# Router logits with the tokens on the moving side, filler matmuls in the routing, and a later clear of the accumulator

### What is the reference?

```
def moe_swiglu(h, router, wg, wu, wd):
    logits = jnp.einsum('bnd,de->bne', h, router).astype(jnp.float32)
    top_v, top_i = lax.top_k(logits, TOP_K)
    probs = jax.nn.softmax(top_v, axis=-1)
    gates = jnp.sum(jax.nn.one_hot(top_i, N_EXPERTS, dtype=jnp.float32) * probs[..., None], axis=-2).astype(h.dtype)
    y = jnp.zeros_like(h)
    for e in range(N_EXPERTS):
        y = y + gates[..., e:e + 1] * swiglu(h, wg[e], wu[e], wd[e])
    return y
...
        hx2 = rms_norm(x, ffn_pre[l]) * (1.0 + sc2) + sh2
        x = x + g2 * rms_norm(channel_mixer(hx2, l, *ffn_params), ffn_post[l])
```

### What was edited?

The router weights (8 columns) become the stationary operand and the 256 tokens the moving one, so eight matmuls of 256 columns take the place of sixteen of 8 columns. The logits come out as 8 x 256, are copied to `lg_rows` and turned back by two transposes into one bank. The logits use bank 0 alone. `keep_busy(2)` adds two matmuls of 256 columns, whose result nothing reads, ahead of the wait for the selection, and again ahead of the first gather. The four clears of `acc` move from ahead of `gathered_lo(0)` to behind `first_job_lo(1)`, with a wait for them.

```diff
-    for t in range(2):
-        add(("logit", t), t)
-    for i in range(2):
-        add(("h2", i), 2 + i)
+    add("logits", 0)
+    add(("h2", 0), 2)
+    add("logits_turned", 1)
+    add(("h2", 1), 3)
     add("rank", 1)
...
             eng.wait_ge(sem("route_in"), 48)
-            banks = [mi_of(("logit", t)) for t in range(2)]
-            for bank, free, full, before_ in banks:
-                eng.wait_ge(free, before_)
+            bank = tile("logits")
             for k in range(KT):
                 eng.wait_ge(sem("hm_ready"), k + 1)
-                for t in range(2):
-                    ins = eng.matmul(banks[t][0][:, 0:NE], HM[:, k, t * P:(t + 1) * P], rw[:, k, :],
-                                     start=(k == 0), stop=(k == KT - 1))
-                    if k == KT - 1:
-                        filled(ins)
+                ins = eng.matmul(bank[0:NE, 0:S], rw[:, k, :], HM[:, k, :], start=(k == 0), stop=(k == KT - 1))
+            filled(ins)
...
-            for i in range(2):
-                turn_tokens(i)
+            def keep_busy(n):
+
+                for _ in range(n):
+                    eng.matmul(pj[0][:, 0:S], ones_d[:], R[:, 0, 0:S], start=True, stop=True)
+
+            turn_tokens(0)
+            b, _, before_ = MISC["logits"]
+            eng.wait_ge(mi_free[b], before_ + 1)
+            bank = tile("logits_turned")
+            for t in range(2):
+                ins = eng.transpose(bank[:, t * NE:(t + 1) * NE], lg_rows[:, t * P:(t + 1) * P], ident[0:NE, 0:NE])
+            filled(ins)
+            turn_tokens(1)
+            keep_busy(2)
             eng.wait_ge(sem("sel_ready"), 1)
             bank = tile("rank")
...
             for i in range(2, 4):
                 turn_tokens(i)
             assert told[0] == MISC_N
+            keep_busy(2)
...
+            bank, free = full_tile("logits")
+            eng.tensor_copy(lg_rows[:], bank[0:NE, 0:S]).then_inc(free, 1)
+            bank, free = full_tile("logits_turned")
+            eng.tensor_copy(lg[:].rearrange("p t e -> p (t e)"), bank[:, 0:2 * NE]).then_inc(free, 1)
+            eng.wait_ge(free, MISC["logits_turned"][2] + 1)
             for t in range(2):
-                bank, free = full_tile(("logit", t))
-                eng.tensor_copy(lg[:, t, :], bank[:, 0:NE]).then_inc(free, 1)
-            for t in range(2):
-                eng.wait_ge(mi_free[MISC[("logit", t)][0]], MISC[("logit", t)][2] + 1)
                 dve.mark(eng.max(top_v[:, t, :], lg[:, t, :]))
...
-            for r in range(4):
-                eng.memset(acc[:, r % 2, r // 2 * 512:(r // 2 + 1) * 512], 0.0).then_inc(sem("acc_done"), 1)
...
             gathered_lo(0)
             first_job_lo(1)
+            for r in range(4):
+                eng.memset(acc[:, r % 2, r // 2 * 512:(r // 2 + 1) * 512], 0.0).then_inc(sem("acc_done"), 1)
+            eng.wait_ge(sem("acc_done"), 4)
             finish(1, (5,))
```

More of the change, by code:

```diff
@@ L370, in trunk_kernel @@
         lg = route("lg", [P, 2, NE], F32)
+        lg_rows = route("lg_rows", [NE, S], F32)
         top_v = route("top_v", [P, 2, 8], F32)
```

### What does the profiler show before the change?

How to read it: one execution, slowest core, us unless ns; L and a number is a source line. 1 busy time by engine, 2 the same in 40 slices (tenths; PEclk the granted TensorE clock), 3 DMA queues, 4 the chain that set the end, 5 groups by cost and what they waited for, 6 DMA issues and landing times.

```text
span 2279.9 us, 30562 instructions
## 1 busy us (share of the span) xinstructions
PE 2218.4 (97%) x11090; PEld 1825.9 (80%) x11090; DVE 1537.9 (67%) x1470; ACT 1270.6 (56%) x1344; POOL 63.5 (3%) x80
## 2 busy tenths in 40 slices
PE   7999999999999989998899999999999999999997
PEld 4788877578888858898688888888888888888886
DVE  4247545443332243675488888888898998888888
ACT  4333353442322245344467777777777777777776
POOL 0600000000000004000000000000000000000000
PEclk9999999999999999999899999999999999999999
DMA  8432336723332263345799999999999999999997
GB/s 297 163 110 83 107 134 217 277 74 102 102 111 92 94 222 123 100 134 178 246 310 369 346 363 345 364 346 362 346 363 361 348 367 339 371 339 366 343 366 270
DMA packets 438826, 567.07 MB, mean 249 GB/s; under 512 B 15264, under 2 KB 376288, under 8 KB 438496
## 3 DMA queue, kind: packets, MB, share of 16 engines
q1 hardware_dynamic: 432656, 556.49, 71.9%
q10 hardware_dynamic: 5632, 6.93, 0.9%
q0 software_dynamic: 464, 2.63, 0.4%
HBM read 558.64 MB, written 7.34 MB: 248 GB/s over the span
## 4 chain that ended last, share of the span: by engine, by line
PE 51%; DVE 1%; ACT 0%; issue 0%; DVEq 0%; ACTq 0%
PE pj L711 16%; PE pj L713 15%; PE pj L712 15%; PE mi L1026 1%; PE mi L1080 1%; PE mi L1036 0%; PE mi L1037 0%; PE mi L996 0%; PE mi L727 0%; PE mi L833 0%; ACT Y L1159 0%; PE mi L1045 0%; PE mi L1006 0%; DVE w_lo L1582 0%; DVE fin L2105 0%
## 5 line engine op out<-in xcount | busy, mean ns | idle before, releaser
L2066 DVE TENSOR_TENSOR mw_lo<-raw_m,mw_hi 128x2048 fp32r<-128x2048 f32 x378 | 865.6, 2292 | 113.7 <-ACT mw_hi L1159 105.3
L1159 ACT ACTIVATE mw_hi<-raw_m 128x2048 fp32r<-128x2048 f32 x380 | 727.3, 1916 | 170.1 <-PE pj L713 170.1
L1582 DVE TENSOR_TENSOR w_lo<-raw,w_hi 128x1024 fp32r<-128x1024 f32 (+1 forms) x180 | 220.1, 1224 | 379.3 <-ACT w_hi L1159 378.9
L711 PE MATMUL pj<-mw_hi,xg_hi 128*128 128x512 f32 x1008 | 393.0, 390 | 1.3 <-DVE xg_lo L2040 1.3
L713 PE MATMUL pj<-mw_hi,xg_lo 128*128 128x512 f32 x1008 | 393.2, 390 | 0.0
L712 PE MATMUL pj<-mw_lo,xg_hi 128*128 128x512 f32 x1008 | 392.9, 390 | 0.0
L711 PE MATMUL pj<-h_hi,w_hi 128*128 128x512 f32 (+1 forms) x928 | 348.1, 375 | 9.3 <-DVE h_lo L1710 9.3
L712 PE MATMUL pj<-h_lo,w_hi 128*128 128x512 f32 (+1 forms) x928 | 340.7, 367 | 0.0
L713 PE MATMUL pj<-h_hi,w_lo 128*128 128x512 f32 (+1 forms) x928 | 340.5, 367 | 0.0
L1159 ACT ACTIVATE w_hi<-raw 128x1024 fp32r<-128x1024 f32 (+1 forms) x180 | 188.5, 1048 | 250.6 <-PE pj L713 191.2
L711 PEld LDWEIGHTS pj<-mw_hi,xg_hi 128*128 128x128 f32 x1008 | 189.6, 188 | 41.1 <-issue 1.5
(11 more groups left out here) (260 smaller groups left out, 2474.2 us busy)
## 6 DMA issues: line engine op xcount, KB each, us to landing
raw_m<-in_moe_w_gate SPq DMA_DIRECT2D x258, 512.0 KB, 4.8
raw_m<-in_moe_w_up SPq DMA_DIRECT2D x258, 512.0 KB, 5.8
raw_m<-in_moe_w_down SPq DMA_DIRECT2D x126, 1024.0 KB
raw<-in_w_in SPq DMA_DIRECT2D x40, 1024.0 KB
ada_z<-in_ada_w SPq DMA_DIRECT2D x31, 1024.0 KB, 11.8
ada_raw<-in_ada_w SPq DMA_DIRECT2D x17, 1024.0 KB, 7.3
raw<-in_ffn_w_gate SPq DMA_DIRECT2D x11, 1024.0 KB
raw<-in_ffn_w_up SPq DMA_DIRECT2D x11, 1024.0 KB
```

The costliest lines, as they stand in the source:

```text
L711: eng.matmul(dst, ah, bh, start=first, stop=False)
L1159: return eng.activation(dst, src, func, **kw)
L1582: tt(slot_of(w_lo, h), raw_half(h), slot_of(w_hi, h), ALU.subtract).then_inc(lo_dve, 1)
L2066: tt(mw_lo[n % HL_M][:], raw_m[n % RAW_M][:], mw_hi[n % HL_M][:], ALU.subtract).then_inc(lo_dve, 1)
```

### What were the times without the change?

| what | us |
|---|---|
| median of three runs | 2282.7 |
| profiled execution, its own time | 2281.68 |
| profiled execution, span | 2279.9 |
| TensorE busy | 2218.4 |
| VectorE busy | 1537.9 |
| ScalarE busy | 1270.6 |
| ScalarE writes the last norm (HM) | 1120.01 to 1124.04 |
| logit matmuls (L996) | 1124.35 to 1131.31 |
| first matmul of the job loop (L711) | starts at 1145.87 |

### Faster or slower?

Change in run time: -0.27%.

The changed kernel takes 2277.15 us, the median of 17 runs (2271.76 to 2282.85); the kernel before, run beside it, takes 2282.85 us (17 runs, 2279.58 to 2286.25). The ratio is 0.9973 with a 95% interval of 0.9966 to 0.9980, about 6.2 us less (4.6 to 7.8); the two medians alone differ by 5.7 us. The profiled execution took 2275.51 us, its span is 2273.7 us.

The account below looks back on a forecast made before the run. The routing, a chain with nothing else on TensorE, was taken to shift the end by what it saves, as TensorE bounds the loop behind. Terms 3 + 2 + 0.6 + 0.6, about 6.2 us, gave 2276.5 us, range 2271.5 to 2282.0.

Parts of the forecast that it names:

- its largest term: Router logits: an end near 1127 instead of 1131.3, less about 1 us for copy and turn back, net 3 us.
- the two terms of 0.6 us: In the sum 3 + 2 + 0.6 + 0.6: one is the moved clears, the other is not named.
- The price of copy and turn: Behind the new logits: copying them and turning them back costs about 1 us.
- The clock term of 2 us: Gathers and first loop matmuls: fillers hold the clock, giving some 2 us and 1.7 us; half counted, 2 us.
- Behind the first units they delay a cut that has slack: Loop start: the four clears, 2.11 us, moved behind the first units, delay only a cut that can wait.
- The 0.6 us for the moved clears: Ahead of the loop: the move alone gives about 0.6 us, more only if the lo gather gets faster.
- The other side: Routing: clock stays at half, new logits take 8.6 us, fillers 2.1 us each, about 2285 us; slower had chance 0.04.

### Why was the prediction right, and where it was off?

**The main cause.** The kernel is 6.2 us faster because the router logits no longer hold up the routing. They no longer wait for a bank that was late (TensorE idled 3.13 us for it before), start 3.2 us sooner, and follow the last norm tile by tile at the full clock. Their end moved from 11.30 to 4.76 us behind the norm's first piece. With the new logits alone, without fillers or moved clears, the kernel took 2277.1 us, 5.5 us below before (ratio 0.9976, 0.9967 to 0.9985), most of the 6.2 us. In the traces, from the norm's first piece to the second job's gather, they give 6.4 of 8.5 us.

**The sum met the medians, in part by luck, and its largest term was too small.** The forecast was 2276.5 us and a gain of 6.2 us; measured were 2277.15 and 6.2. The traces show a stretch 8.5 us shorter, so the terms, which were worked out from the trace, came out too small by 2.3 us together; why the whole kernel gains less than its stretch stays open. One of the two terms of 0.6 us was the moved clears, and the other had no source. The forecast gave the logits 3 us net, expecting them to end near 1127 instead of 1131.3, because part of them would run at the lower clock before it recovered, and to pay 1 us for the copy and the turn back. The clock did not fall at all: the early start removed the idle time in which it fell before. The eight products ran at full clock in 3.62 us, or 0.45 us each where the forecast took 0.54 us from the row of a single one, and the selection was ready at 7.11 us instead of 12.76, 5.65 us sooner. The price of copy and turn was right: from the logits' end to the selection 2.35 us instead of 1.46, 0.9 us more. So this part gave 5.65 us where 3 were forecast; all that follows gave 2.8 us where 3.2 were.

**The shape needs the early start.** The forecast priced them as one. The old products with only the bank changed reach the second job 3.85 us sooner in the trace, but at the lower clock almost throughout (6.68 us at a mean of 0.52; 2279.03 us, ratio 0.9992, 0.9983 to 1.0001). The new shape with the late bank is worth nothing (2283.36 us, ratio 1.0003): TensorE idles 3 us, the clock falls, and the eight matmuls take 6.06 us. Together they give 6.4 us in the trace. The Trainium skill ("TensorE: Matmul & The Clock Gate", Part 2, LDWEIGHTS) says that a weight load's time goes with its number of columns. The traces agree in the direction, not in proportion: at 0.50 the typical load of the old products, 128 columns, takes 0.333 us and that of the new ones, 8 columns, 0.133 us.

**The clock term of 2 us was about right for the routing, but half of its reasoning was given back.** The forecast counted on two faster gathers and a loop that starts at full clock (1.7 us, a figure without a row; TensorE's work on the first two units fell from 8.18 to 6.63 us), and took half. The clock stayed at 1.00 in both traces of the changed kernel and fell in the one without fillers, 11.8 us behind the norm's first piece. Without fillers the kernel reaches the second job 1.7 us later, but at 2276.81 us it is not told apart in the medians. Of the two gathers of tokens only the second gains, the one on their lower parts (1.97 against 3.65 us); the first one's gain goes into the wait for ScalarE, which cuts a unit of weights for 1.91 us in between. The loop's full-speed start was lost again: from its first matmul to the third unit it took 8.10 us instead of 8.18.

**"Behind the first units they delay a cut that has slack" was the step that failed.** The four clears of 2.11 us now stand ahead of VectorE's cut of the loop's third unit (one unit is 128 x 2048 weights), and TensorE, fast now, waits 1.47 us for that cut. Before the change the cut ended 2.38 us ahead of the third unit, room enough for the clears, but with a loop that starts at the lower clock; the full clock takes 1.55 us of that room, and the clears need more than what is left. The 0.6 us for the moved clears was in the right region: against the new logits alone they bring 0.40 us without the fillers. With the fillers they bring 1.8 us in the trace. An estimate from TensorE's work of 6.63 us on the first two units puts 0.6 us of that down to the clears themselves; the rest comes because clears ahead of the tile leave TensorE idle for 2.96 us, and the clock falls at the end of it. At 2276.38 us (ratio 0.9978) the kernel with the fillers and the clears put back is not told apart from the changed one in the medians.

**The other side**, 2285 us with the clock at half throughout and fillers of 2.1 us each in the chain, did not come: the clock stayed at 1.00, and each pair of fillers took 1.03 us. The first pair ended before the selection was ready (7.03 against 7.11 us), and the second cost nothing: the second gather started at 14.39 us with the fillers and at 14.38 us without them, as ScalarE's cut of weights holds it in both.

### What carries over to other kernels?

Before giving a small product another shape, look at what its bank waits for: here a buffer number was the way to the gain, and the shape paid only once the product followed its producer without an idle stretch. A term of "faster clock" should be followed past the matmuls to the next engine in the chain, since ScalarE took back the faster gather and VectorE the faster loop start (1.47 us of waiting). Work moved off one chain lands ahead of something else; measure the slack there with the new speeds, not the old ones.

### What did the runs show of the hardware?

TensorE counted as busy is not TensorE at full clock: the old products with an early start ran 6.68 us without a gap; the granted clock fell in the first 0.61 us and stayed at 0.50, and before the change it stayed at 0.50 from the logits to the loop. The 256-column products that started at 0.50 (the new logits with the late bank) were followed by its return: 0.59 in their own stretch, 0.93 in the next. The Trainium skill ("TensorE: Matmul & The Clock Gate", Part 1) says that the monitor behind the clock runs free of the kernel's start, so the same code can meet it in another phase. The traces agree with that as far as they go: the routing without fillers lost the clock about 9.2 us behind the norm's first piece with the new logits alone (1127.90), and about 11.8 us behind it (1133.84) with the clears moved too, with the same instructions on TensorE up to there.

The trunk, with the same code in every kernel, reached the norm's first piece anywhere from 1116.92 to 1124.12 us in eight traces. That spread of 7.2 us is larger than the effect studied, so single spans say nothing here. The stretch from that piece to the second job's gather, free of it, repeated to 0.01 us in the two traces of the changed kernel.
